# A two-model chain in float32: the modulated norms of its last four layers worked per token stream, and the second weight block's split cut in three

## The diff under test

In six norms, the last row's square is taken for the latent tokens as soon as they are written, then for the context tokens. The partition sums and the inverse roots are made for 256 tokens at a time in two PSUM banks, and VectorE starts the latent half of row 0 behind the first root. TensorE takes row 0 in two halves of the tokens. The second weight block's split, so far in two halves ahead of the root, is in three pieces: rows 0 and 1 ahead, rows 2 and 3 behind operand row 3, rows 4 to 7 behind operand row 4. Operand row 1's low half is made before row 2's part. Five norms lose their two filling products, and a block of modulation products that stood inside the sum follows it.

```diff
 OUT_ROWS = (1, 3)
 
 
+ROWS = (slice(0, 2), slice(2, 4), slice(4, KC))
+
+
+def by_streams(i, which):
+
+    return (i, which) != (0, 0) and paired(i, which)
+
+
+
 def paired(i, which):
 
     return i < LAYERS - 1 or which == 0
...
                 between()
         g["unit"] += 1
 
-    def first_units(x, tokens, kc=KC, tail=4, single=False):
+    def first_units(x, tokens, kc=KC, tail=4, single=False, streams=False):
...
         out = lambda n, c: bank[2 * ((first + n) % SPL) + c][0:wide(n), 0:tokens[n]]
         for n, c in columns:
             pe.wait_ge(*R.next("chunk_taken", made(n)))
-        for k in range(kc - tail):
+        if streams:
+            for st in range(2):
+                pe.wait_ge(*R.next("part_lo" if st else "stream_lo"))
+                part = slice(st * S, (st + 1) * S)
+                for n, c in columns:
+                    if st == 0 and c == 0:
+                        pe.wait_ge(*R.next("rows_lo" if n else "lo_ready"))
+                    if part.stop <= tokens[n]:
+                        three(out(n, c)[:, part], w(n, 0, c), [h[:, 0, part] for h in x], st == 0, False)
+            yield 0
+        for k in range(1 if streams else 0, kc - tail):
             pe.wait_ge(*R.next("part_lo"))
             for n, c in columns:
                 if k == 0 and c == 0:
                     pe.wait_ge(*R.next("lo_ready"))
+                if streams and k == 2 and (n, c) == (1, 0):
+                    pe.wait_ge(*R.next("rows_lo"))
                 three(out(n, c), w(n, k, c), [h[:, k, 0:tokens[n]] for h in x], k == 0, False)
             yield k
         for m, (n, c) in enumerate(columns):
+            if streams and (n, c) == (1, 0):
+                pe.wait_ge(*R.next("lo_ready"))
             for k in range(kc - tail, kc):
                 if m == 0:
                     pe.wait_ge(*R.next("part_lo"))
...
         for _ in range(n):
             mm(out[:, :], ones, cst("restart"), start=True, stop=True)
 
-    def norm_sum(t, n=KC, within=None):
+    def norm_sum(t, n=KC):
 
         if g["norms"]:
             pe.wait_ge(*R.next("stat_read"))
         g["norms"] += 1
         pe.wait_ge(*R.next("square_summed", n - 2))
         mm(bank[4][:, 0:t], ones, b.part[2][:, 0:t], start=True, stop=False)
-        if within:
-            within()
         pe.wait_ge(*R.next("square_ready", n))
         mm(bank[4][:, 0:t], ones, b.part[(n - 1) % 2][:, 0:t], start=False, stop=True).then_inc(*R.made("sum_ready"))
+
+    def norm_sums():
+
+        if g["norms"]:
+            pe.wait_ge(*R.next("stat_read"))
+        g["norms"] += 1
+        pe.wait_ge(*R.next("square_summed", KC - 2))
+        for st in range(2):
+            mm(bank[(4, 7)[st]][:, 0:S], ones, b.part[2][:, st * S:(st + 1) * S], start=True, stop=False)
+        for st in range(2):
+            if st:
+                pe.wait_ge(*R.next("square_ready", KC))
+            else:
+                pe.wait_ge(*R.next("stream_square"))
+            mm(bank[(4, 7)[st]][:, 0:S], ones, b.part[(KC - 1) % 2][:, st * S:(st + 1) * S], start=False, stop=True) \
+                .then_inc(*R.made("sum_ready"))
 
 
     pe.wait_ge(R.sems["dve_step"], 3)
...
     def behind_norm(i, which, t, tokens, **kw):
 
+        if i == LAYERS - 1 and which:
+            norm_sum(t)
+            keep_on(2, bank[7])
+            return
         if i == LAYERS - 1:
-            norm_sum(t)
-            keep_on(2 if which else 4, bank[7])
-            if which:
-                return
-            for _ in first_units(b.xn, tokens, **kw):
+            norm_sums()
+            keep_on(4, bank[6])
+            for _ in first_units(b.xn, tokens, streams=True, **kw):
                 pass
             return
         m = which * GAPM
...
         if i == 0 and which == 0:
             both_sums()
             block()
+            keep_on(1, bank[7])
         else:
-            norm_sum(t, within=block)
-        keep_on(1 if i == 0 and which == 0 else 2, bank[7])
+            norm_sums()
+            block()
         block()
-        for k in first_units(b.xn, tokens, **kw):
+        for k in first_units(b.xn, tokens, streams=by_streams(i, which), **kw):
             if k == 3:
                 mod_sums(plain_blocks(i + 1) + m + GAPM - 1, i + 1, bank[5])
...
             .then_inc(*R.made("hi_ready" if half else "half_ready"))
         g["unit"] += half
 
+    def split_rows(n):
+
+        u = g["unit"]
+        pos = blocks[u]
+        if n == 0:
+            act.wait_ge(R.sems[f"raw_loaded{pos % RAW}"], 16 * (pos // RAW + 1))
+            act.wait_ge(*R.next("chunk_ready", 2, "hl_free"))
+        nc.scalar.copy(b.whi[u % SPL][:, ROWS[n], :], b.raw[pos % RAW][:, ROWS[n], :]).then_inc(*R.made("rows_hi"))
+        g["unit"] += n == 2
+
     def part(dst, src=None, width=None, by_chunk=None):
 
         if by_chunk is None:
...
             for c in range(2):
                 R.n["evac"] += 1
                 if half and k == 3 and c == 1:
-                    split_half(0)
+                    split_rows(0)
+                    last_square()
+                    continue
                 act.wait_ge(R.sems["chunk_taken"], R.value("evac"))
                 square(2 * k + c, b.x[:, 2 * k + c, 0:t], t)
         return body
 
-    def rstd(t, width, ahead=True):
+    def last_square():
+
+        c = KC - 1
+        act.wait_ge(*R.next("square_summed"))
+        act.wait_ge(*R.next("stream_taken"))
+        fn(b.part[c % 2][:, 0:S], b.x[:, c, 0:S], ACT.Square).then_inc(*R.made("stream_square"))
+        act.wait_ge(R.sems["chunk_taken"], R.value("evac"))
+        fn(b.part[c % 2][:, S:T2], b.x[:, c, S:T2], ACT.Square).then_inc(*R.made("square_ready"))
+
+    def rstds():
 
         R.next("square_summed")
-        if ahead:
-            split_half(1)
+        for st in range(2):
+            r = b.rstd[:, st * S:(st + 1) * S]
+            told = "stat_read" if st else "act_step"
+            act.wait_ge(*R.next("sum_ready"))
+            fn(r, bank[(4, 7)[st]][:, 0:S], ACT.Ln, bias=b.small[:, 63:64], scale=1.0 / D).then_inc(*R.made(told))
+            act.wait_ge(*R.own(told))
+            fn(r, r, ACT.Exp, scale=-0.5).then_inc(*R.made("rstd_ready"))
+
+    def rstd(t, width):
+
+        R.next("square_summed")
         rstd_of(t, width)
 
     def rstd_of(t, width):
...
                 last = high(s)
             last.then_inc(*R.made("part_hi"))
             g["part"] += 1
+            if by_streams(i, which) and c in (1, 2):
+                split_rows(c)
 
     def wide_gates(t):
         def body(k):
...
     for i in range(LAYERS):
         t = S if i == LAYERS - 1 else T2
         if i:
-            rstd(T2, D)
+            rstds()
         operand_parts(i, 0, T2)
         if i % 3 == 0:
             gla(i, t)
...
             conv()
         else:
             attention()
-        rstd(t, D, ahead=paired(i, 1))
+        if by_streams(i, 1):
+            rstds()
+        else:
+            rstd(t, D)
         operand_parts(i, 1, t)
 
         def hidden(k):
...
             ins.then_inc(*R.made(told))
         g["unit"] += half
 
+    def split_rows(n):
+
+        u = g["unit"]
+        dve.wait_ge(*R.next("rows_hi"))
+        ttn(b.wlo[u % SPL][:, ROWS[n], :], b.raw[blocks[u] % RAW][:, ROWS[n], :], b.whi[u % SPL][:, ROWS[n], :],
+            ALU.subtract).then_inc(*R.made("lo_ready" if n == 2 else "rows_lo"))
+        g["unit"] += n == 2
+
     def part(width):
 
         if g["part"] >= 4:
...
     def norm_mod(i, which, t):
 
         ahead = i < LAYERS - 1
-        if paired(i, which):
+        streamed = by_streams(i, which)
+        if streamed:
+            split_rows(0)
+        elif paired(i, which):
             split_half(0)
             split_half(1)
         dve.wait_ge(*R.next("rstd_ready"))
...
                     dve.wait_ge(R.sems["part_hi"], first + 1)
                 last = stt(b.xn[1][:, c, o:o + S], b.part[(first + c) % 4][:, o:o + S], mcol(i, 3 * which, c, s),
                            b.xn[0][:, c, o:o + S], ALU.add, ALU.subtract)
+                if streamed and c == 0 and s == 0:
+                    last.then_inc(*R.made("stream_lo"))
             last.then_inc(*R.made("part_lo"))
         first = g["part"]
         for c in range(KC):
             p = part(t)
             for s, o in streams(t):
+                if streamed and c == 0 and s:
+                    dve.wait_ge(*R.next("rstd_ready"))
                 sc = 2 * (which * KC + c) + s
                 scale = scales[:, c:c + 1] if i == 0 and which == 0 and s == 0 else b.modg[i % 2][:, sc:sc + 1]
                 last = stt(p[:, o:o + S], b.x[:, c, o:o + S], scale, b.rstd[:, o:o + S], ALU.mult, ALU.mult)
                 if c == 0 and s == 0 and t > S:
                     last.then_inc(*R.made("stream_ready"))
             last.then_inc(*R.made("part_ready"))
-            if c == 0:
-                second_half(0)
-            elif c > 1:
```

(22 more changed lines are left out.)

## The program it belongs to

```python
D_MODEL = 1024; SEQ = 256; CTX_LEN = 256; DEPTH_2 = 4; D_FF_2 = 4 * D_MODEL

def rms_norm(x, g):
    xf = x.astype(jnp.float32)
    y = xf * lax.rsqrt(jnp.mean(xf * xf, axis=-1, keepdims=True) + EPS)
    return (y * g.astype(jnp.float32)).astype(x.dtype)

def sq_relu_mlp(h, w_in, w_out):
    return jnp.square(jax.nn.relu(h @ w_in)) @ w_out

for i in range(DEPTH_2):
    last = i == DEPTH_2 - 1
    mod_l = (silu_c @ w_mod[i] + b_mod[i])[:, None, :]
    mod_c = (silu_cc @ w_mod[i] + b_mod[i])[None, None, :]
    sh1_l, sc1_l, gt1_l, sh2_l, sc2_l, gt2_l = jnp.split(mod_l, 6, axis=-1)
    sh1_c, sc1_c, gt1_c, sh2_c, sc2_c, gt2_c = jnp.split(mod_c, 6, axis=-1)
    h_l = rms_norm(x_lat, g_norm_mix[i]) * (1.0 + sc1_l) + sh1_l
    h_c = rms_norm(x_ctx, g_norm_mix[i]) * (1.0 + sc1_c) + sh1_c
    ...     # y_c, y_l: gated linear attention (i = 0, 3), convolution (1), attention (2)
    x_lat = x_lat + gt1_l * y_l
    h_l = rms_norm(x_lat, g_norm_mlp[i]) * (1.0 + sc2_l) + sh2_l
    x_lat = x_lat + gt2_l * sq_relu_mlp(h_l, w_mlp_in[i], w_mlp_out[i])
    if not last:
        x_ctx = x_ctx + gt1_c * y_c
        h_c = rms_norm(x_ctx, g_norm_mlp[i]) * (1.0 + sc2_c) + sh2_c
        x_ctx = x_ctx + gt2_c * sq_relu_mlp(h_c, w_mlp_in[i], w_mlp_out[i])
```

## Where the time went without the edit

| what | before |
| --- | --- |
| time, median of 3 (lowest to highest) | 2902.66 us (2902.04 to 2904.5) |
| the profiled execution's own time | 2903.97 us |
| its span | 2902.1 us |
| TensorE products busy | 2823.9 us (97%) |
| TensorE weight loads busy | 2321.6 us (80%) |
| VectorE busy | 1832.7 us (63%) |
| ScalarE busy | 1146.5 us (40%) |
| GpSimd busy | 320.3 us (11%) |
| chain that ended last | PE 86%, DVE 9%, ACT 3%, issue 2%, POOL 1% |
| PE waits for the low half of a norm's row (xnlo, L2708) | 9.7 us in 16 waits |
| PE waits for the copied modulation rows (modrow, L2301) | 6.1 us in 7 waits |

### Profiler output for the unedited kernel

How to read it: one execution, slowest core, us unless ns; L and a number is a source line. 1 busy time by engine, 2 the same in 40 slices (tenths; PEclk the granted TensorE clock), 3 DMA queues, 4 the chain that set the end, 5 groups by cost and what they waited for, 6 DMA issues and landing times.

```text
span 2902.1 us, 43225 instructions
## 1 busy us (share of the span) xinstructions
PE 2823.9 (97%) x18330; PEld 2321.6 (80%) x18330; DVE 1832.7 (63%) x2666; ACT 1146.5 (40%) x1654; POOL 320.3 (11%) x290
## 2 busy tenths in 40 slices
PE   9999999999999999999999999999999999999999
PEld 8888888997865788877657888777678888696899
DVE  4476777557465577764876777656756777547554
ACT  3245574444245422233244222334532232327443
POOL 1000002111001201112002011100120111100110
PEclk9999999999999999999999999999999999999999
DMA  8937424454211334532203344321034443221453
GB/s 296 331 132 262 145 88 174 175 187 179 101 54 35 145 145 175 184 135 102 74 30 145 145 180 183 131 108 64 16 116 174 160 182 138 102 103 60 145 177 129
DMA packets 59616, 406.74 MB, mean 140 GB/s; under 512 B 6520, under 2 KB 9848, under 8 KB 11168
## 3 DMA queue, kind: packets, MB, share of 16 engines
q1 hardware_dynamic: 58224, 399.74, 37.8%
q0 software_dynamic: 1200, 4.23, 0.5%
HBM read 402.34 MB, written 1.09 MB: 139 GB/s over the span
## 4 chain that ended last, share of the span: by engine, by line
PE 86%; DVE 9%; ACT 3%; issue 2%; POOL 1%; DVEq 0%; ACTq 0%; POOLq 0%
PE bank L640 25%; PE bank L642 24%; PE bank L641 24%; DVE xnlo L2708 1%; DVE part L2717 1%; DVE wlo L2242 1%; PE bank L746 1%; PE bank L1275 1%; PE bank L1387 1%; PE bank L1369 1%; PE bank L1353 1%; ACT whi L1481 1%; ACT xnhi L1804 1%; PE bank L770 1%; PE bank L1225 1%
## 5 line engine op out<-in xcount | busy, mean ns | idle before, releaser
L2242 DVE TENSOR_TENSOR wlo<-raw,whi 128x2048 fp32r<-128x2048 f32 (+2 forms) x260 | 591.3, 2274 | 408.7 <-ACT whi L1481 408.5
L1481 ACT CAST whi<-raw 128x2048 fp32r<-128x2048 f32 (+2 forms) x260 | 487.6, 1876 | 644.7 <-PE bank L642 639.4
L640 PE MATMUL bank<-xnhi,whi 128*128 128x512 f32 (+2 forms) x1760 | 656.1, 373 | 19.4 <-DVE xnlo L2708 9.7
L642 PE MATMUL bank<-xnhi,wlo 128*128 128x512 f32 (+2 forms) x1760 | 644.9, 366 | 0.0
L641 PE MATMUL bank<-xnlo,whi 128*128 128x512 f32 (+2 forms) x1760 | 643.1, 365 | 0.0
L640 PEld LDWEIGHTS bank<-xnhi,whi 128*128 128x128 f32 (+1 forms) x1760 | 330.9, 188 | 116.9 <-issue 49.5
L642 PEld LDWEIGHTS bank<-xnhi,wlo 128*128 128x128 f32 (+1 forms) x1760 | 330.9, 188 | 57.7 <-issue 0.7
L641 PEld LDWEIGHTS bank<-xnlo,whi 128*128 128x128 f32 (+1 forms) x1760 | 331.0, 188 | 53.9 <-issue 0.7
L640 PE MATMUL bank<-hidhi,whi 128*128 128x512 f32 (+1 forms) x1024 | 373.4, 365 | 0.1
L642 PE MATMUL bank<-hidhi,wlo 128*128 128x512 f32 (+1 forms) x1024 | 372.3, 364 | 0.0
L641 PE MATMUL bank<-hidlo,whi 128*128 128x512 f32 (+1 forms) x1024 | 372.1, 363 | 0.0
(11 more groups left out here) (414 smaller groups left out, 4064.6 us busy)
## 6 DMA issues: line engine op xcount, KB each, us to landing
raw<-in_wall SPq DMA_DIRECT2D x317, 1024.0 KB, 4.8
vraw<-in_wall SPq DMA_DIRECT2D x60, 1024.0 KB, 4.8
x<-in_x SPq DMA_DIRECT2D x2, 1024.0 KB, 6.8
bias<-relative_offsets POOLq DMA_DIRECT2D x2, 768.0 KB, 6.8
x<-relative_offsets POOLq DMA_DIRECT2D x2, 768.0 KB, 8.9
out<-x SPq DMA_DIRECT2D x1, 1024.0 KB, 4.8
aqk<-aqk POOLq DMA_DIRECT2D x2, 256.0 KB, 3.3
cst<-in_cst SPq DMA_DIRECT2D x1, 492.0 KB, 10.6
```

The costliest lines, as they stand in the source:

```text
L640: mm(out, wh, xh, start=first, stop=False)
L642: return mm(out, wl, xh, start=False, stop=last)
L1481: nc.scalar.copy(b.whi[u % SPL][:, rows, cols], b.raw[pos % RAW][:, rows, cols]).then_inc(*R.made("hi_ready"))
L2242: ttn(b.wlo[u % SPL][:, rows, cols], b.raw[blocks[u] % RAW][:, rows, cols], b.whi[u % SPL][:, rows, cols], ALU.subtract).then_inc(*R.made( ...
```

## A guess before measuring

TensorE was taken as the limit, through a VectorE chain at each modulated norm. 1.8 + 0.5 + 0.8 - 1.4 = 1.7 us, in six norms 10 us, plus a small part of 7 us for the clock: 2914 us, 2902 to 2923.

## On the chip

Run time went up by 0.8%.

The changed kernel takes 2929.05 us (median of 4 runs, 2922.45 to 2931.15), the kernel before 2903.58 us beside it: ratio 1.008, 95% interval 1.0068 to 1.0092. It is slower by some 25 us.

The account below looks back on a forecast made before the run.

Parts of the forecast that it names:

- VectorE's end, not the first row, sets the time: At modulated norms the turn waits for VectorE's copy after the whole norm; predicted VectorE's end 1.7 us later per norm.
- the root: Head of each changed norm: with 256 tokens instead of 512, the first inverse root comes an estimated 1.4 us sooner.
- the two pieces of the split: Behind the root on VectorE: six eighths of the second block's split stand between operand pieces, about 1.8 us.
- the wait for the second root: On VectorE: the second root comes some 0.9 us behind the first, priced at 0.5 us of wait.
- the wait for ScalarE in row 1: Row 1 closes without row 2's parts in between, so VectorE waits for ScalarE's 0.92 us, some 0.8 us net.
- A sixth norm costs the same: In the sixth norm one product column is narrow and VectorE sets the pace anyway, so 1.7 us are lost too.
- TensorE would stand 3.5 us ahead of the turn: At norms with modulation rows, TensorE stands idle some 3.5 us before the turned rows.
- The clock behind that wait: Behind TensorE's wait the granted clock falls, about 1.5 us lost a norm, 7 us in five, only a small part counted.
- The strongest way to the other side: Pieces fit into VectorE's waits for ScalarE; the earlier start survives at 1.5 us in six norms, 2894 us; faster: chance 0.13.

## Afterwards

### Why the prediction was wrong

The main cause of the outcome: in five norms VectorE finishes its rows about 1.7 us later, while TensorE's first products come 1.8 us sooner, so TensorE stands 3.6 us instead of 0.5 us ahead of the turn, the products that turn the next layer's modulation sums into columns; and behind each of these waits its granted clock is 0.50 for 3 to 6 us. Of the 25.8 us between the two profiled spans, VectorE's later end cost 8.4 us and the clock behind the turns 11.3 us. With nothing but the turn moved, behind the last four rows of one more column of products, the changed kernel took 2900.62 us instead of 2929.05, 0.9983 of the kernel before. Of these 28.4 us, 24.5 lie in the five norms; 4.0 us come from the first norm of layer 0, which the change leaves alone but whose turn the move shifts too.

- **VectorE's end, not the first row, sets the time: right.** The first products came 1.8 us sooner and the copied modulation rows 1.64 us later (TensorE waited 21.4 us for them in the whole execution, 6.1 us before). The terms of the sum held one by one, in the first changed norm: the root 1.56 us sooner (1.4 predicted), the two pieces of the split 0.60 + 1.14 = 1.74 us (1.8), the wait for the second root 0.33 us (0.5), the wait for ScalarE in row 1 0.98 us where it was 0.19 (0.8 net). Net 1.64 to 1.81 us a norm were measured, against 1.7.
- **A sixth norm costs the same: right, nearly.** In layer 3's first norm, up to the first product of gv with kdt, the granted clock is 1.00 in both kernels' traces: that product starts 103.33 us behind the sum of squares before and 104.75 us after (104.74 to 104.75 us in three other runs with the same code and the whole clock there). That is 1.42 us, against 1.7. So the six norms cost 8.4 + 1.4 = 9.8 us through VectorE, and 10 were predicted. Further on to the next norm another 1.3 us are lost; the clock falls there in both kernels, at other places, and what this part comes from stays open.
- **TensorE would stand 3.5 us ahead of the turn: right**, 3.58 to 3.60 us in all five norms.
- **The clock behind that wait: the step that failed.** The prediction read a row that shows the effect, a granted clock of 0.56 behind the idle stretches at the last norm, priced it at 1.5 us a norm, 7 us in five, and then counted "a small part of it", about 1.3 us of its 2914, without a reason from a row. A closer row stood in the same trace: in the first norm of layer 0 the kernel before waits 2.89 us ahead of a turn, and the products behind it start 0.43 us apart instead of 0.23. In the changed kernel the clock fell behind all five turns, and in three of them the price was too low as well: 1.58, 2.36, 2.93, 2.89 and 1.56 us were lost behind them, 11.3 us together. With three filling products in the wait, the clock stayed at 1.00, VectorE's end stayed where it was, and the time was 2917.39 us, so that this part is shown and not only argued. With it counted at 11.3 us, the sum is 2902.66 + 9.8 + 11.3 = 2924 us. Most of the other 5 us lie in stretches whose code the change leaves alone (1.8 us ahead of the first changed norm, 1.2 us in the convolution, 1.3 us in layer 3), and no run gives their cause.
- **The strongest way to the other side, the pieces fitting into VectorE's waits: wrong.** The kernel before with the turn moved was as quick over the five norms (1530.26 us) as the changed one with the same move (1530.82 us). The earlier start is used up by the later end even where no turn waits. Nor has VectorE a wait of over 0.2 us from the first piece on in the first changed norm, so there was nothing for the pieces to fit into. In time the changed kernel is 0.9983 and the kernel before 0.9969 of the unmoved kernel before, each with the turn moved, so the change gains nothing there either.

The page "TensorE: Matmul & The Clock Gate" of the Trainium skill (Part 1, "What's actually happening") says that the array's clock has two levels, 2.4 and 1.2 GHz, and is set by how busy the engine has lately been. The traces agree: 1.00 and 0.50, and in these five norms 0.50 only in or behind a wait.

### What to carry to other kernels

When a chain of several engines feeds TensorE, look for the latest thing that TensorE waits for in the stage, here a copy for another layer queued behind the last row; an earlier first product only makes that wait longer. A wait of TensorE costs twice if the clock falls behind it: if the trace has one case of that behind a like wait, count it in full for every such wait. A step that nothing near needs is first moved out of the way of the wait, which here was worth more than the whole rework of the norms: alone, in the kernel before, it gave 0.9969 of the time. And when one edit acts in more places than were counted, look at each before the forecast is called right: over half of that gain (4.8 of 8.9 us) came from a norm that the argument had left out.

### What the runs showed of the hardware that was not expected

- How long TensorE waits ahead of the turn does not alone say whether the clock falls. Behind the waits of 3.6 us in the changed kernel it was 0.50 in five norms of five, for 3 to 6 us. Behind 3.18 us (two of the split's pieces on GpSimd) it fell in four of five, behind 2.56 us (two filling products put back ahead of row 0) in two of five, behind 1.0 us (three filling products in the wait) in none of five. But behind the wait of 2.9 us in the first norm of layer 0 it fell in all six traces that have that wait.
- VectorE's operations with two inputs in SBUF stand while GpSimd subtracts: with two of the split's pieces moved to GpSimd, two operations of 0.87 us together took 3.03 us beside a GpSimd subtraction of 2.56 us. The page "SBUF — State Buffer" of the Trainium skill ("Who interferes with whom") says that a VectorE instruction with two inputs in SBUF contends with a GpSimd instruction that reads SBUF, and that the ports they share are an exclusive lock. The trace agrees: VectorE's pair ends at 988.71 us, 0.28 us behind GpSimd's end at 988.43.
- A filling product of 128 by 512 in float32 takes 0.88 us (6.17 us for seven). It stands in the trace as two records, and the 0.47 us of one of them had been taken for the whole.
